# Second layer of a two-block transformer in float32: projection order, gates kept in SBUF, split logits of attention C

## The edit

1. The step of `in3` for columns 512 to 1023 uses PSUM banks 0 and 1 and goes last; the four-tile step (columns 1024 to 1535) goes second. The chunks of the gate vector move with them.
2. The transposes and splits of `Prep` run beside the chunks of the last step of `in3`, not behind it; the VectorE work of `p8_squares` is in three hooks, `in3_low`'s is spread in another way.
3. The rows of pass C0 are loaded once the first two steps of `in3` are stored, ahead of chunk 3 of `in3_g0`, and its shaping starts beside the last chunk of `in3`; the row places of C0 go from five to three.
4. The gate groups are no longer stored and read back: the first goes to `gate_c`, the others stay in the stage buffers of their banks.
5. The logits of attention C, before one float32 product, are three fp32r products of split operands (`qCT`, `qCL`, `kCT`, `kCL`), as in attention D.
6. The rotary work for passes D1 to D3, before in one hook behind unit 3, is in three hooks behind units 2, 3 and 4.
7. In `Feed` with a shift, ScalarE forms `a_hi` from PSUM in place of VectorE. The shares of the slots in `at3` are a little different.

```diff
+        def keep_silu(dst=None):
+            return dict(kind="keep", func=ACT.Tanh, scale=0.5, rows=P, silu=True, dst=dst, free=None)
...
-        parts3 = [(0, TX, G), (G, TX, G), (2 * G, T4, G), (3 * G, TX, G), (4 * G, T4, 320)] + \
+        parts3 = [(0, TX, G), (G, T0, G), (2 * G, T4C, G), (3 * G, TX, G), (4 * G, T4, 320)] + \
                 [(2368, TX, G)] + [(2368 + j * G, T0 if j == 2 else TX, G) for j in range(1, 4)]
-        in3 = [group(ow, c, tl, x512, store_silu(to(U3, c)) if c >= 2368 else store(to(U3, c)), width=w)
+        in3 = [group(ow, c, tl, x512, keep_silu() if c >= 2368 else store(to(U3, c)), width=w)
                for c, tl, w in parts3]
-        stages["in3_low"], stages["in3"] = Stage(in3[3:5]), Stage(in3[0:3])
+        stages["in3_low"], stages["in3"] = Stage(in3[3:5]), Stage([in3[0], in3[2], in3[1]])
...
-        gate_spots = [(0, 2), (0, 5), (1, 2), (1, 5)] + [(2, c) for c in range(8)] + [(2, c) for c in (0, 2, 4, 6)]
+        gate_spots = [(0, 2), (0, 5), (2, 0), (2, 1)] + [(1, c) for c in range(8)] + [(1, c) for c in (0, 2, 4, 6)]
...
+                    if e.get("free"):
+                        e["free"](act)
...
+                kept = s.evac["dst"](tt) if s.evac["kind"] == "keep" and s.evac["dst"] else t
+                nc.vector.scalar_tensor_tensor(out=kept, in0=t, scalar=1.0, in1=acc[:, bank, 0:s.width], op0=ALU.add,
...
+            def turn(self, pe, u):
+                i, b = self.units[u]
+                pe.wait_ge(xn_ready, self.x0 + i + 1)
+                if u >= 2 or (self.u0 and u == 0):
+                    u_ = u if u else 1
+                    pe.wait_ge(pl_done, self.u0 + u_ - 1)
+                for j in range(self.nb):
+                    last = nc.tensor.transpose(acc[:, self.bank(u), j * P:(j + 1) * P],
+                                               self.src(i)[:, (b * 4 + j) * P:(b * 4 + j + 1) * P], ident[:, :])
+                last.then_inc(tr_done, 1)
+
+            def hi(self, act, u):
+                i, b = self.units[u]
+                if u == 0:
+                    self.after(act)
+                act.wait_ge(tr_done, self.u0 + u + 1)
+                src = acc[:, self.bank(u), 0:self.nb * P].rearrange("p (k t) -> p k t", k=self.nb)
+                nc.scalar.activation(self.dst(a_hi, self.tts[i], b), src, ACT.Copy).then_inc(v_done, 1)
+
+            def lo(self, dve, u):
+                i, b = self.units[u]
+                if u == 0:
+                    self.after(dve)
+                dve.wait_ge(v_done, self.u0 + u + 1)
+                src = acc[:, self.bank(u), 0:self.nb * P].rearrange("p (k t) -> p k t", k=self.nb)
+                hi, lo = self.dst(a_hi, self.tts[i], b), self.dst(a_lo, self.tts[i], b)
+                nc.vector.tensor_tensor(lo, src, hi.bitcast(F32), ALU.subtract).then_inc(pl_done, 1)
...
-                            last = nc.scalar.activation(acc[:, self.bank(u), src], acc[:, self.bank(u), src],
-                                                        ACT.Identity, bias=t, scale=g)
+                            nc.scalar.activation(acc[:, self.bank(u), src], acc[:, self.bank(u), src],
+                                                 ACT.Identity, bias=t, scale=g).then_inc(fd_cp, 1)
+                            fd_copies["n"] += 1
+                    if self.shift is not None:
+                        act.wait_ge(fd_cp, fd_copies["n"])
+                        last = nc.scalar.activation(a_hi[:, self.whole(u)], acc[:, self.bank(u), :], ACT.Copy)
                 last.then_inc(fd_hi, 1)
 
             def lo(self, dve, u):
                 dve.wait_ge(fd_hi, self.u0 + u + 1)
                 hi, lo = a_hi[:, self.whole(u)], a_lo[:, self.whole(u)]
-                if self.shift is not None:
-                    nc.vector.tensor_copy(hi, acc[:, self.bank(u), :]).then_inc(fd_cp, 1)
-                    fd_copies["n"] += 1
-                    dve.wait_ge(fd_cp, fd_copies["n"])
...
+                if rows_at is not None:
+                    after.setdefault(rows_at, []).insert(0, ("rows", self.passes[0]))
...
+                                if u == 4 and p.kept:
+                                    for bank, _ in p.kept.tiles:
+                                        dve.wait_ge(acc_free[bank], p.kept.fill[bank] + 1)
+                                elif u == 4:
+                                    dve.wait_ge(gate_there, 16 * p.gates_end)
...
+        def ctx_read(eng):
+            wide = stages["in3"].steps[1]
+            for bank, _ in wide.tiles:
+                wait_done(eng, wide, bank)
+        p8q = Prep("p8q", [(2, 0, 0), (3, 1, 0)], 4, 0, ctx_read, lambda i: lr[:, 2 + i, 0:512])
+        p8k = Prep("p8k", X4, 2, 512, ctx_read, lambda i: lr[:, i, 512:768], 1024)
+        for n, (g, u) in enumerate([(p8q, u) for u in range(2)] + [(p8k, u) for u in range(4)]):
+            stages["in3"].hook("pe_pre", 2, n, lambda pe, g=g, u=u: g.turn(pe, u))
+            stages["in3"].hook("act", 2, n + 1, lambda act, g=g, u=u: g.hi(act, u))
+            stages["in3"].hook("dve", 2, n + 1, lambda dve, g=g, u=u: g.lo(dve, u))
...
-        stages["in3_low"].hook("dve", 0, 1, lambda dve: dve_evac(dve, stages["out2"].steps[3], stages["out2"].steps[3].tiles[2:4]))
-        stages["in3_low"].hook("act", 0, 2, lambda act: out2_square(act, 3, (0, 1)))
+        for t in range(2):
+            stages["in3_low"].hook("dve", 0, 2 + t, lambda dve, t=t: dve_evac(dve, stages["out2"].steps[3], stages["out2"].steps[3].tiles[2 + t:3 + t]))
+            stages["in3_low"].hook("act", 0, 3 + t, lambda act, t=t: out2_square(act, 3, (t,)))
         stages["in3_low"].hook("dve", 0, 5, lambda dve: out2_reduce(dve, 0))
-        for r in range(7):
-            stages["in3_low"].hook("dve", r // 4, 2 * (r % 4), lambda dve, r=r: out2_rows(dve, r + 1))
+        for r, (i, c) in enumerate(((0, 0), (0, 1), (0, 3), (0, 6), (0, 7), (1, 1), (1, 3))):
+            stages["in3_low"].hook("dve", i, c, lambda dve, r=r: out2_rows(dve, r + 1))
...
+        qCT, kCT, oC = ar("qCT", [P, 2, 4, P], F32R), ar("kCT", [P, 512], F32R), [ar(f"oC_{i}", [P, 2, 4, HD]) for i in range(2)]
+        qCL = place("qCL", [P, 2, 4, P], ar.regions[2][0], F32R)
         qDT, qPT = ar("qDT", [P, 2, 2, P], F32R), ar("qPT", [P, 2, 2, P], F32R)
         kDT_at = ar.regions[2][0]
         kDT, kPT, oD = ar("kDT", [P, 2, 512], F32R), ar("kPT", [P, 512], F32R), [ar(f"oD_{i}", [P, 2, 2, HD]) for i in range(2)]
+        kCL = place("kCL", [P, 512], kDT_at + 4096, F32R)
...
+            ops = ((y[0], x1, s, ALU.mult), (y[1], x2, s, ALU.mult), (x1, x1, c, ALU.mult), (x2, x2, c, ALU.mult),
+                   (x1, x1, y[1], ALU.subtract), (x2, x2, y[0], ALU.add))
+            for dst, a, b, op in ops[part[0]:part[1]]:
+                link(nc.vector.tensor_tensor(dst, a, b, op))
...
+        def gate_of(step, qt, c0, g):
+            bank = step.tiles[qt][0]
+            return stage_bufs[bank][:, c0 + g * HD:c0 + (g + 1) * HD]
...
-            p.gate = (gates3(it), gate_c[:, :, :, :].rearrange("p t h d -> p t (h d)"), lat(U3, 2368 + it * 512, 512))
+            p.kept = gates3(it)
+            if it == 0:
+                p.kept.evac["dst"] = lambda tt: gate_c[:, tt - 2, :, :].rearrange("p h d -> p (h d)")
...
-                p.jobs.append(([qC[:, t, g, :] for g in range(4)], qCT[:, t, :, :].rearrange("p g n -> p (g n)"), SCALE))
-            p.jobs.append(([kC[:, t, :] for t in range(4)], kCT[:, :], 1.0))
+                qhi, qlo = [x[:, t, :, :].rearrange("p g n -> p (g n)") for x in (qCT, qCL)]
+                p.jobs.append(([qC[:, t, g, :] for g in range(4)], qhi, qlo, (0, P), SCALE))
+            p.jobs.append(([kC[:, t, :] for t in range(4)], kCT[:, :], kCL[:, :], (0, P), 1.0))
+            p.exact = {0: 3}
             for g in range(4):
                 for qt in range(2):
-                    p.units.append(Unit([qCT[:, qt, g, :]], [kCT[:, :]], [vC[:, t, :] for t in range(4)], 512,
-                                        oC[it][:, qt, g, :], gate=gate_c[:, qt, g, :]))
+                    qh, ql = qCT[:, qt, g, :], qCL[:, qt, g, :]
+                    p.units.append(Unit([qh, qh, ql], [kCT[:, :], kCL[:, :], kCT[:, :]], [vC[:, t, :] for t in range(4)], 512,
+                                        oC[it][:, qt, g, :], gate=gate_of(p.kept, qt, 0, g) if it else gate_c[:, qt, g, :]))
             return p
...
-            p.gate = (gates3(2 + it // 2), gate_d[:, :, :, :].rearrange("p t h d -> p t (h d)"),
-                      lat(U3, 3392 + it * 256, 256))
+            p.kept = gates3(2 + it // 2)
...
+            def turn_sin(dve):
                 dve.wait_ge(rows_in, 16 * p.rows_end)
-                turn_pairs(link, qD[:, :, :, :], HD, 32, cs)
+                turn_pairs(link, qD[:, :, :, :], HD, 32, cs, (0, 2))
+
+            def turn_cos(dve):
+                turn_pairs(link, qD[:, :, :, :], HD, 32, cs, (2, 4))
+
+            def turn_sum(dve):
```

(100 more changed lines are left out.)

## The computation

```python
def rmsnorm(x, g): return x * lax.rsqrt(mean(x * x, -1) + EPS) * g
def apply_rope(x, cs):
    x1, x2 = jnp.split(x, 2, axis=-1)
    return jnp.concatenate([x1 * cos - x2 * sin, x1 * sin + x2 * cos], axis=-1)
...
# second_block, layer l = 1 (no context output)
h, hc = (rmsnorm(t, norm_g[1]) * (1 + scale_t) + shift_t for t in (x, cx))
u, uc = h @ o_w_in[0], hc @ o_w_in[0]                  # 2048 -> 4416 (C 1536, D 832, gates 2048)
# mixer C: 8 query heads, 2 key/value heads, width 128
q, k = rope(rmsnorm(q, q_g)), rope(rmsnorm(k, k_g));  y1 = softmax(q k^T * 128**-0.5) v
# mixer D: 8 heads, logits over 128 + 64 columns
q = rmsnorm(cq, q_a_g) @ w_q_b;  kv = rmsnorm(ckv, kv_a_g) @ w_kv_b
q_pe, kpe = rope(q_pe), rope(kpe);  y2 = softmax([q_nope, q_pe] [k_nope, kpe]^T * 192**-0.5) v
y = concatenate([y1, y2]) * silu(ug)
x = x + gate * (y @ w_o[1])
return rmsnorm(x, final_g)
```

## Where the time went without the edit

| | us |
|---|---|
| median of 3 runs | 3038.93 (3036.07 to 3045.76) |
| profiled execution | 3041.19, span 3039.4 |
| TensorE busy (PE) | 2954.6 (97%) |
| VectorE busy (DVE) | 1941.2 (64%) |
| ScalarE busy (ACT) | 1246.5 (41%) |
| GpSimd busy (POOL) | 225.3 (7%) |
| DMA | 615.27 MB, mean 202 GB/s |

### Profiler output for the unedited kernel

The page is one execution under the profiler, slowest core; times in us unless marked ns, Lnnn a source line. Parts: engine busy times, 40 slices in busy tenths (PEclk is TensorE's granted clock), DMA queues, the critical chain, the costliest instruction groups (busy, mean ns, idle before and its releaser), DMA issues.

```text
span 3039.4 us, 37254 instructions
## 1 busy us (share of the span) xinstructions
PE 2954.6 (97%) x14143; PEld 2409.8 (79%) x14143; DVE 1941.2 (64%) x2728; ACT 1246.5 (41%) x2011; POOL 225.3 (7%) x322
## 2 busy tenths in 40 slices
PE   8999999999999999999999999999999999999998
PEld 7897688888888888888887877777778887777777
DVE  5886466678769888888765544445445436655555
ACT  5443354543444344444553233333343324334443
POOL 1000000010001010000100000000001000111000
PEclk9999999999999999999999999999999999999999
DMA  7988956568768888888755643423335534765444
GB/s 259 296 296 272 304 168 185 150 202 276 257 222 265 278 264 273 270 263 275 263 181 173 197 145 97 147 97 110 121 99 170 174 98 152 258 212 178 148 137 160
DMA packets 316673, 615.27 MB, mean 202 GB/s; under 512 B 29597, under 2 KB 90234, under 8 KB 315600
## 3 DMA queue, kind: packets, MB, share of 16 engines
q1 hardware_dynamic: 296012, 544.74, 55.6%
q0 software_dynamic: 19520, 66.83, 6.2%
q10 hardware_dynamic: 964, 1.33, 0.2%
HBM read 570.04 MB, written 43.95 MB: 202 GB/s over the span
## 4 chain that ended last, share of the span: by engine, by line
PE 90%; DVE 5%; ACT 2%; issue 1%; DMA 1%; POOL 0%; SPq 0%; ACTq 0%; POOLq 0%; DVEq 0%
PE acc L683 27%; PE acc L685 26%; PE acc L684 26%; PE acc L1481 3%; PE acc L1451 2%; DVE w_lo L505 1%; PE acc L1469 1%; PE acc L1057 1%; PE acc L1449 1%; ACT w_hi L499 1%; PE acc L1429 1%; PE acc L776 0%; PE acc L712 0%; DMA gk<-in_d_kv_a_g 0%; PE acc L613 0%
## 5 line engine op out<-in xcount | busy, mean ns | idle before, releaser
L683 PE MATMUL acc<-w_hi,a_hi 128*128 128x512 f32 (+3 forms) x3736 | 1487.8, 398 | 23.6 <-DVE w_lo L505 15.1
L685 PE MATMUL acc<-w_hi,a_lo 128*128 128x512 f32 (+3 forms) x3736 | 1452.2, 389 | 0.0
L684 PE MATMUL acc<-w_lo,a_hi 128*128 128x512 f32 (+3 forms) x3736 | 1450.7, 388 | 0.0
L505 DVE TENSOR_TENSOR w_lo<-raw,w_hi 128x1024 fp32r<-128x1024 f32 (+3 forms) x778 | 932.7, 1213 | 446.1 <-ACT w_hi L499 441.2
L499 ACT ACTIVATE w_hi<-raw 128x1024 fp32r<-128x1024 f32 (+3 forms) x778 | 805.6, 1047 | 751.6 <-PE acc L685 701.9
L683 PEld LDWEIGHTS acc<-w_hi,a_hi 128*128 128x128 f32 x3736 | 706.1, 189 | 183.7 <-DVE w_lo L505 28.3
L685 PEld LDWEIGHTS acc<-w_hi,a_lo 128*128 128x128 f32 x3736 | 705.0, 189 | 143.6
L684 PEld LDWEIGHTS acc<-w_lo,a_hi 128*128 128x128 f32 x3736 | 706.6, 189 | 127.5 <-issue 0.5
L542 DVE SCALAR_TENSOR_TENSOR lanes_b<-raw,ct,lanes_b 128x1024 f32<-128x1024 f32 x150 | 189.5, 1305 | 0.0
L542 DVE SCALAR_TENSOR_TENSOR lanes_c<-raw,ct,lanes_c 128x1024 f32<-128x1024 f32 x120 | 156.8, 1350 | 0.0
L1527 ACT ACTIVATE pb<-acc,at_st 128x256 f32<-128x256 f32 (+4 forms) x144 | 71.2, 494 | 155.4 <-DVE at_st L1632 99.2
(11 more groups left out here) (438 smaller groups left out, 1768.9 us busy)
## 6 DMA issues: line engine op xcount, KB each, us to landing
raw<-in_w_mod SPq DMA_DIRECT2D x192, 512.0 KB, 4.7
raw<-in_w_in SPq DMA_DIRECT2D x128, 512.0 KB, 4.9
raw<-in_w_mlp_in SPq DMA_DIRECT2D x128, 512.0 KB, 4.4
raw<-in_w_mlp_out SPq DMA_DIRECT2D x128, 512.0 KB, 5.5
raw<-in_e_w_in SPq DMA_DIRECT2D x104, 512.0 KB, 4.4
raw<-in_w_o SPq DMA_DIRECT2D x64, 512.0 KB, 4.9
raw<-in_o_w_in SPq DMA_DIRECT2D x64, 512.0 KB, 5.1
raw<-in_w_in SPq DMA_DIRECT2D x56, 448.0 KB, 4.9
```

What stands on the lines that cost most here:

```text
L505: nc.vector.tensor_tensor(w_lo[:, n % SPLITS, 0:size], raw[:, r % RAWS, 0:size], w_hi[:, n % SPLITS, 0:size].bitcast(F32), ALU.subtract)\
L683: nc.tensor.matmul(o, s.lhs(0, kt, tt), wh, start=kt == 0 and not s.goes_on, stop=False)
L684: nc.tensor.matmul(o, s.lhs(0, kt, tt), wl, start=False, stop=False)
L685: last = nc.tensor.matmul(o, s.lhs(1, kt, tt), wh, start=False, stop=end)
```

## Measured

The edit saved 1.2% of the run time.

The kernel after takes 3005.74 us (median, 3004.09 to 3009.44) beside 3041.05 us for the kernel before on the same chip: the ratio is 0.9884, with a 95% interval of 0.9869 to 0.9900, some 35 us less. The profiled execution has a span of 3007.6 us, against 3039.4 us.

The account below looks back on a forecast made before the run. TensorE was taken as the limit, with only its gaps to win; gains of 9.5, 2.5, 2.7 and 2 us summed to 16.7 us, giving 3022 us, range 3010 to 3034 us.

Parts of the forecast that it names:

- Step 1: Stage borders: four stretches with TensorE gaps, 7.7 us idle, 12.8 us with lower clock; three quarters taken, 9.5 us gain.
- Step 2: The copy moving from VectorE to ScalarE: said to be on no path that ends last, given no gain.
- Step 3: Reading back of gates leaves the chain, where one transfer stands with 4.76 us; 2.5 us gain counted.
- Step 4: Rotary work in parts: gives back perhaps 2 us of TensorE's 6.0 us waits for outputs of D on VectorE.
- Step 5: Attention C logits: three split products about 0.70 us against 0.87 us for float32, over 16 units, 2.7 us gain.
- The way to the other side: Last projection step: VectorE late for weight splits, six new gaps cost 28 us against 17 gained, 3050 us; slower 0.07.

## Review

### Why the gain was forecast at half its size

The main cause of the 35 us is that TensorE waits far less for VectorE and for transfers around the last projection and in the last attention, and that its clock falls less behind those waits. Gaps of 0.3 us or more from 2480 us on were 31.5 us before and 8.6 us after, 22.9 us less. The granted clock of the stretches there (0.98 over 87 us, 0.97 over 54 us, 0.89 over 32 us, 0.99 over 248 us before; 0.99 over 229 us and 1.00 in the others after) makes up some 7 us more by estimate, and the cheaper logits 2.7 us. That is 33 of the 35 us that the changed pieces lost; the rest lies in smaller gaps and the rounding of the clock. The prediction had the mechanism and the direction. Its sum of 16.7 us was too small in four of its five steps. The largest miss was the first step, and the one term without a size was the second.

**Step 1: the gaps at the stage borders, taken as 9.5 us. Mis-sized: it was worth some 17 us.** It counted four stretches of 10 us, 7.7 us idle and 5.1 us of clock, and took three quarters. The first step of `in3` and the piece of `in3_g0` alone lost 11.2 us from before to after, and the rows of C0 add some 6 us at the start of the region. Single parts put back showed: with the transposes of the latent rows behind the projection, that border took 6.0 us more, and the projection without them 1.8 us less; with the rows of the first C pass loaded and shaped late, the region took 6.2 us more; with the squares in one burst, the first step of `in3` took 4.8 us more. The four stretches missed some 5.8 us of waits: 1.0 us of a wait of 3.5 us that runs on past 2740 us, 1.7 us of one that begins ahead of 2690 us, and the whole of one of 1.5 us at 2630 us and of one of 1.6 us at 2753 us. And the discount of a quarter had no ground at the borders of the projection, where all of these waits went; at the start of C0 2.7 us of 7.0 us stayed. There the prediction put a wait of 1.9 us down to the shaping of rows on VectorE, but VectorE was itself waiting 2.5 us for GpSimd's row sums, and with the gates kept on chip alone that wait was gone.

**Step 2: the work of `in3_low` and the copy that moves to ScalarE, taken as nothing ("on no path that ends last"). Wrong.** The copy and the work that moved with it to other chunks got no share of the sum. `in3_low` became 5.2 us shorter, and with its hooks and the copy as before it was 5.0 us longer again, with TensorE waiting 2.5 us for scaled rows while VectorE was busy for 9.90 of 10 us. The waits list of the kernel before had it: 2.5 us for `rows`, 1.9 us for `a_lo`. The prediction read the waits from 2600 us on only, and this stage lies ahead of that. Whether the copy or the places of the other work carried more of the 5.0 us stays open.

**Step 3: the gates' round trip, taken as 2.5 us. Mis-sized: not far off alone, far too small in the whole.** The gates kept on chip alone, on the kernel before, gave 4.6 us (ratio 0.9985, 0.9976 to 0.9994). Taken out of the finished kernel the same part cost 14.6 us (ratio 0.9932 against 0.9884). In the trace of before the trip took 10.3 us from the issue of the store to the first use (2815.48 to 2825.75 us), but held TensorE for only 1.6 us there, as its gate group ended 2.5 us after the first logits of the second C pass; the stores held back GpSimd's row sums and with them TensorE for 1.9 us more at the start of C0. With all else changed the group ended 8.6 us after the first logits, and most of the 8.65 us of store and load stood in the open: TensorE waited 6.1 and 3.7 us, and its clock was at 0.51 in the stretch of 10 us in which the first wait ended. So it is the part that lets the others keep their gain. Why the passes leave the trip so little room is settled only in part: with the old shares of the slots beside the round trip the group ended 6.0 us after the first logits, the single gaps fell (6.1 to 3.5 us, 3.7 to 0.5 us), others rose, and the time stayed at 3020 us. The Trainium skill, "DMA: Bandwidth & Descriptors", section "Anatomy of one DMA — SWDGE (gpsimd) path", puts a fixed cost of about 2 us on each transfer, mostly the confirmation that the last byte has landed. The trace agrees in kind, with 4.3 us from the issue of the store to that of the load and 4.3 us more until the gate was used; no run here splits these into a fixed part and bytes.

**Step 4: the rotary work, taken as 2 us of 6.0. Mis-sized.** In one hook again it cost 6.3 us of the region, 5.8 us by the ratio. The waits for outputs of D, 6.0 us before, were 0.6 us after, so nearly all went and not a third; with the one hook back 4.2 us stood there again, and all gaps of the region grew by 3.8 us. The rest of the 6.3 us is mostly clock, at 0.86 and 0.66 in the two stretches around the gaps. The prediction reckoned no clock for gaps inside the passes. The trace that it read gave no sign of one at the two longest of them: the clock stayed at 1.00 there.

**Step 5: the logits, taken as 2.7 us. Right for the product.** Three split products took 0.70 us and the float32 product 0.87 us in the chain. With the float32 product put back the time was 2.7 us more and the region 1.9 us, as a wait of 1.1 us for the split of the keys went with the splits. The Trainium skill, "FP8 and Floating Point Precision", section "TensorE Precision Notes", says that a true float32 product takes four passes through the array; if each split product takes one, three against four would be 0.65 us by an estimate from that page, and the trace is 0.05 us above it.

**The way to the other side**, six new gaps in the last projection step from the work set into it, did not come. The two later steps of `in3` took 67.57 us in both kernels, although the second form holds the six units of transposes as well (65.80 us without them): the wait of 1.5 us for a weight split that stood in the first form is gone. TensorE was busy for 10.00 of 10 us beside a VectorE busy for up to 9.86.

The single costs of taking a part out add up to 42 us by the ratios, more than the 35 us of the whole. The gates can account for the excess: 14.6 us as the last part in, 4.6 us as the first. The pieces agree: with the gates at the 4.9 us of the region that they gave alone, the rows at 6.2, the rotary work at 6.3 and the logits at 1.9 us, the region should lose 19.3 us, and it lost 18.6 us.

### What to carry to other kernels

Count the gaps of the limiting engine over the whole stretch that a change touches, stage by stage from its waits list, and add the lower clock behind each: here gaps were two thirds of the gain and a lower clock about a fifth. A round trip through DRAM of 10.3 us that holds the limiting engine for 1.6 us where it is used is hidden by the slack of its neighbours; when other parts of the same change take that slack away it costs most of its length, so parts that make room and parts that use it belong in one sum. A VectorE at 64% over the kernel can still be the limit in a stage where it is busy for 9.9 of 10 us.

### What the runs showed of the hardware that was not expected

What a wait of TensorE costs in clock did not follow from its length. Around a wait of 6.1 us the granted clock was 0.51 in one stretch of 10 us, around waits of 1.1 and 2.1 us it was 0.66, and around two of 1.8 and 1.0 us 0.83. But in the kernel before, a wait of 3.0 us in D0 left it at 1.00, and so did 1.2 to 1.6 us idle at the start of C0 in the kernel after. The same waits for scaled rows, 2.5 us in `in3_low`, came with a lower clock in the kernel before (first and second line: D0, `in3_low`) and without one when only the gates were kept on chip (third line, `in3_low`):

```profile
2870.00:2880.00 10.00, 7.02 (x46) 6.08 (x45) 6.63 (x16) 3.89 (x7) 0.00 (x0) 1.00 0.38 129
2540.00:2550.00 10.00, 9.22 (x40) 7.65 (x41) 9.90 (x15) 5.98 (x11) 0.99 (x1) 0.83 0.48 136
2540.00:2550.00 10.00, 8.69 (x44) 7.30 (x45) 9.89 (x16) 7.56 (x13) 0.47 (x1) 1.00 0.50 140
```

So a single stretch does not price a gap; over the whole of what changed, 22.9 us less of gaps came with some 7 us less of clock.

And a VectorE that is busy for 9.79 to 9.86 of 10 us, beside 89 and 96% of the DMA engines' time, did not hold TensorE up by any visible amount; with the squares of the latent rows in one burst ahead of a weight split, TensorE waited 3.1 us in the first step of `in3`.
